# Keys and mixers' results transposed by DMA in a hybrid decoder layer

### What does this kernel compute?

```python
def hgrn2_recurrence(q, logf, k, v, s0):          # per chunk of 64 tokens, per head
    b = jnp.cumsum(logf, axis=2); b_last = b[:, :, -1:]
    qd = q * jnp.exp(b); kd = k * jnp.exp(-b)
    scores = jnp.where(causal, jnp.einsum('bnthk,bnshk->bnhts', qd, kd), 0.0)
    o_intra = jnp.einsum('bnhts,bnshv->bnthv', scores, v)
    k_end = k * jnp.exp(b_last - b)
    ds = jnp.einsum('bnshk,bnshv->bnhkv', k_end, v)       # tokens are contracted
    ...                                                   # s = decay * s + ds; o_inter = qd s
def hgrn2_mixer(...):
    o = rmsnorm(o, gnorm_w) * jax.nn.silu(zg)             # gnorm_w: 128 values, for every head
def decoder_layer(...):
    mod = (jax.nn.silu(c) @ w_ada + b_ada)[:, None, :]
    sh1, sc1, g1, sh2, sc2, g2 = jnp.split(mod, 6, axis=-1)
    h = rmsnorm(x, norm_pre_mix) * (1.0 + sc1) + sh1
    zq, zf, zi, zg, zu, zv = split(h @ w_in)
    oa, s_new = hgrn2_mixer(zq, zf, zi, zg, lb, gnorm_w, s0)
    ob, v_rows = chunk_mlp_mixer(zu, zv, ln_v_g, ln_v_b, w_spatial, b_spatial)
    m = jnp.concatenate([oa, ob], axis=-1) @ w_out        # 1024 x 1024
    x = x + g1 * rmsnorm(m, norm_post_mix)
    h2 = rmsnorm(x, norm_pre_ffn) * (1.0 + sc2) + sh2
    f = (jax.nn.silu(h2 @ w_gate) * (h2 @ w_up)) @ w_down
    return x + g2 * rmsnorm(f, norm_post_ffn), s_new, v_rows
```

### What does the change do?

The keys and the mixers' results are transposed by DMA, issued on SyncE's queue in every round, in place of TensorE's transposes and ScalarE's copies; the half of gnorm_w goes once onto the first half of w_out's rows. The quarters of w_ada are computed two to a bank, in bank 5, and get a third buffer for their loads, one quarter more ahead. The scaling of x's groups and the samples' value rows move to other places in VectorE's order, with the squares of group 1 ahead of the second tile's values on ScalarE. The samples' bias moves into the buffer hSb.

```diff
-            out += [("sc", m), ("kt", m), ("spt", m)]
+            out += [("sc", m), ("spt", m)]
...
-        if m is not None:
-            out.append(("tr", m))
...
-        hS = T("hS", [128, 8, 128], BF16)
+        hSb = T("hSb", [128, 2048], BF16)
...
-        adq_at = [qk[1][:, 0:2048], qk[1][:, 2048:4096]] + [(xS_b, Gbc1_b)[n % 2] for n in range(14)]
+        adq_at = [qk[1][:, 0:2048], qk[1][:, 2048:4096]] + [(xS_b, Gbc1_b, hSb[:])[n % 3] for n in range(14)]
...
+        second_of_pair = lambda sec, k: (sec, k - k % 2 + 1)
...
+            elif nm == "adq":
+                fills[key] = ([5], [bank_drain.get(5)] if key[2] % 2 == 0 else [])
+                bank_drain[5] = e_mq.by(second_of_pair(*key[1:]) + (0,))
+                continue
...
             def state_step(i):
                 out = take("ds", i)
-                e.wait_ge(*e_kc.by(i))
+                e.wait_ge(*l_kt.by(i))
...
             def project_out(i):
                 take("wo", i)
-                e.wait_ge(*e_oT.by(i))
+                e.wait_ge(*l_oT.by(i))
...
-            def keys_out(i):
-                e.wait_ge(*e_kt.by(i))
-                if i > 1:
-                    e.wait_ge(*e_ds.by(i - 1))
-                e.activation(out=ktok_of(i), in_=bankb(b_of("kt", i))[:, 0:512], func=AF.Copy).then_inc(*e_kc.at(i))
...
-            def mixed_out(i):
-                e.wait_ge(*e_tr.by(i))
-                if i != 1:
-                    e.wait_ge(*e_wo.by(before(i)))
-                src = bankb(b_of("tr", i))
-                e.activation(out=oabT_f[:, 0:512], in_=src[:, 0:512], func=AF.Copy, scale=gnh[:, 0:1])
-                e.activation(out=oabT_f[:, 512:1024], in_=src[:, 512:1024], func=AF.Copy).then_inc(*e_oT.at(i))
...
             spatial_values(1)
+            norm_squares("1")
             spatial_values(2)
-            norm_squares("1")
             spatial_values(3)
...
             i_.then_inc(*e_suD.at("bias"))
+            scale("1")
             stats(2)
...
             normed_values(3)
-            scale("1")
             stats(4)
...
+                if r == 2 and s < 5:
+                    scale(NORM_OF_SLOT[s], range(2, 4))
                 if v is not None:
                     scan(*gh)
...
                 if R == 9:
                     decay_q(*gh)
+                    e.wait_ge(*l_wo.by(0))
+                    e.tensor_scalar(out=wO[:, 0:4 * D], in0=wO[:, 0:4 * D], scalar1=gnh[:, 0:1], scalar2=None, op0=ALU.mult).then_inc(*e_suD.at("gw"))
...
-                    if r == 1:
-                        scale(NORM_OF_SLOT[s], range(2, 4))
-                if R in (19, 20):
+                if R == 19:
                     value_rows(v)
-                if R == 20:
-                    scale("B")
...
                 if 8 <= R <= 13:
-                    for n in range(4 + 2 * (R - 8), 6 + 2 * (R - 8)):
-                        e.wait_ge(*e_adq.by(QUARTERS[n - 2]))
+                    for n in range(5 + 2 * (R - 8), min(7 + 2 * (R - 8), 16)):
+                        e.wait_ge(*e_adq.by(QUARTERS[n - 3]))
                         load_quarter(n)
...
+            def keys_transposed(i):
+                e.wait_ge(*e_kf.by(i))
+                if i > 1:
+                    e.wait_ge(*e_ds.by(i - 1))
+                e.dma_start(out=ktok_of(i).rearrange("p (h k) -> p h k", h=4), in_=kf_of(i), transpose=True).then_inc(*l_kt.at(i))
+
+            def mixed_transposed(i):
+                e.wait_ge(*e_on.by(i))
+                e.wait_ge(*e_ob.by(i))
+                if i != 1:
+                    e.wait_ge(*e_wo.by(before(i)))
+                e.dma_start(out=oabT[:], in_=oab[:], transpose=True).then_inc(*l_oT.at(i))
...
-                for j in SEQ_AT.get(R, [])[0:2]:
+                for j in SEQ_AT.get(R, [])[0:1]:
+                    store_s0(j)
+                if m is not None:
+                    mixed_transposed(m)
+                if R < 23:
+                    keys_transposed(R - 6)
+                for j in SEQ_AT.get(R, [])[1:2]:
                     store_s0(j)
                 if x is not None:
                     store_x1(x)
```

More of the change, by code:

```diff
@@ L46 @@
 SEQ_AT = {R: list(range(4 * (R - 21), 4 * (R - 20))) for R in range(21, 25)}
-AFTER_UNIT = {0: [("biasS",), ("sc", 0), ("spt", 0)], 1: [("o", 0)], 2: [("gr", 1)], 3: [("gb", 1), ("gr", 2)], 4: [("gb", 2), ("tr", 0)],
+AFTER_UNIT = {0: [("biasS",), ("sc", 0), ("spt", 0)], 1: [("o", 0)], 2: [("gr", 1)], 3: [("gb", 1), ("gr", 2)], 4: [("gb", 2)],
               6: [("wo", 0)], 9: [("gr", 3)], 10: [("gb", 3)], 11: [("tS", "S2", 0), ("tS", "S2", 1)]}
@@ L121, in pe_order @@
         out += units[0:1]
-        if R == 21:
-            out.append(("kt", 0))
         out += seqs[0:1]
@@ L219, in build_nc @@
         lng = T("lng", [128, 512], F32); lnb = T("lnb", [128, 512], F32)
-        Bias = T("Bias", [128, 2, 512], F32)
+        Bias = T("Bias", [128, 512], F32)
         wsT = T("wsT", [128, 2, 512], BF16)
@@ L252, in build_nc @@
         ktm = [lng[:].bitcast(BF16)[:, k * 512:(k + 1) * 512] for k in range(2)]
-        hS_f = hS[:].rearrange("p k n -> p (k n)")
+        hS_f = hSb[:, 0:1024]
+        hS = hS_f.rearrange("p (k n) -> p k n", k=8)
+        BiasS = hSb[:, 1024:2048].bitcast(F32)
         ktok_of = lambda i: ktok[:] if i else hS_f[:, 0:512]
@@ L299, in build_nc @@
         e_suA = Ev("act_setup", ["colv", "ABt", "cth", "scT", "ws"])
-        e_suD = Ev("dve_setup", ["Ms", "Esel", "ABs", "AB0", "AB4", "AB8", "gnh", "c1", "c2", "ws0", "wr", "rs", "bias", "ws1", "biasS"])
+        e_suD = Ev("dve_setup", ["Ms", "Esel", "ABs", "AB0", "AB4", "AB8", "gnh", "c1", "c2", "ws0", "wr", "rs", "bias", "ws1", "gw", "biasS"])
         e_ada = Ev("pe_ada", [1, 0]); e_adq = Ev("pe_adq", QUARTERS)
@@ L310, in build_nc @@
         l_ada = [Ev("ld_ada%d" % sec, range(2), 16) for sec in range(2)]
-        l_adq = [Ev("ld_adq%d" % k, [q for n, q in enumerate(QUARTERS) if n % 4 == k], 16) for k in range(4)]
+        l_adq = [Ev("ld_adq%d" % k, [q for n, q in enumerate(QUARTERS) if n % 5 == k], 16) for k in range(5)]
         WP = [(F_, 0), (Q_, 0), (F_, 1), (Q_, 1), I_, V_, U_, G_]
@@ L347, in build_nc @@
         e_kx = Ev("pool_kx", PT); e_kf = Ev("pool_kf", TK)
-        e_sc = Ev("pe_sc", TO); e_scm = Ev("dve_scm", TO); e_kt = Ev("pe_kt", made("kt")); e_kc = Ev("act_ktok", made("kt"))
+        e_sc = Ev("pe_sc", TO); e_scm = Ev("dve_scm", TO); l_kt = Ev("ld_ktok", TK, 16)
         e_spt = Ev("pe_spt", TO); e_mx = Ev("dve_mx", TO); e_ob = Ev("pool_ob", TO)
@@ L351, in build_nc @@
         e_o = Ev("pe_o", TO); e_osq = Ev("act_osq", [(i, h) for i in TO for h in range(4)]); e_po = Ev("pool_ro", TO); e_on = Ev("dve_on", TO)
-        e_tr = Ev("pe_tr", TO); e_oT = Ev("act_oabT", TO)
+        l_oT = Ev("ld_oabT", TO, 16)
         e_s0b = Ev("act_s0bf", range(NSAMP)); e_oi = Ev("pe_oi", range(NSAMP)); e_km = Ev("dve_ktm", range(NSAMP))
@@ L374, in build_nc @@
                   "zi": lambda i: e_vt.by(i), "zv": lambda i: e_gv.by(i), "zu": lambda i: e_uu.by(i), "zg": lambda i: e_sg.by(i),
-                  "sc": lambda i: e_scm.by(i), "kt": lambda i: e_kc.by(i), "spt": lambda i: e_mx.by(i), "tr": lambda i: e_oT.by(i),
+                  "sc": lambda i: e_scm.by(i), "spt": lambda i: e_mx.by(i),
                   "ds": lambda i: e_st.by(i), "o": lambda i: e_on.by(i), "wo": lambda i: e_mt.by(("m", i)), "dn": lambda i: e_mt.by(("d", i)),
@@ L416, in build_nc @@
                 bs = [3 + key[1]]
-            elif nm == "ds" and key[1] < 14 or nm == "tr" and 0 < key[1] < 14:
+            elif nm == "ds" and key[1] < 14:
                 bs = [4]
@@ L465, in quarter @@
                 n = QUARTERS.index((sec, k))
-                e.wait_ge(*l_adq[n % 4].by((sec, k)))
+                e.wait_ge(*l_adq[n % 5].by((sec, k)))
                 w = adq_at[n].rearrange("p (k n) -> p k n", k=8)
                 for jj in range(2):
-                    i_ = project(out[:, jj * 17:(jj + 1) * 17], lambda kc: w[:, kc, jj * 128:(jj + 1) * 128], lambda kc: scT[:, kc, :])
+                    i_ = project(out[:, (2 * (k % 2) + jj) * 17:(2 * (k % 2) + jj + 1) * 17], lambda kc: w[:, kc, jj * 128:(jj + 1) * 128], lambda kc: scT[:, kc, :])
                 i_.then_inc(*e_adq.at((sec, k)))
@@ L501, in scores @@
                 i_.then_inc(*e_sc.at(i))
[L503 to L508, removed]
             def spatial(i):
@@ L558, in sequence @@
                 i_.then_inc(*e_sds.at(j))
[L560 to L566, removed]
             def project_out(i):
                 take("wo", i)
-                e.wait_ge(*e_oT.by(i))
+                e.wait_ge(*l_oT.by(i))
                 if i == 1:
-                    e.wait_ge(*l_wo.by(0))
+                    e.wait_ge(*e_suD.by("gw"))
                 for half in range(2):
@@ L680, in pe_program @@
                     e.wait_ge(*e_suD.by("bias"))
```

(45 more changed lines are left out.)

### What did one profiled run look like?

One profiled execution on the slowest core, in us unless ns is written; L12 is line 12 of the kernel. 1 busy time (PEld: TensorE's weight loads), 2 busy tenths in 40 slices (PEclk: granted clock), 3 DMA queues, 4 the chain that ended last, 5 costly groups with the idle time before them and its releaser, 6 DMA issues.

```text
span 982.0 us, 15921 instructions; the slowest of 8 cores (965.4 to 982.0 us)
## 1 busy us (share of the span) xinstructions
PE 853.8 (87%) x5104; PEld 437.0 (45%) x5104; DVE 398.6 (41%) x617; ACT 312.1 (32%) x647; POOL 428.6 (44%) x490
## 2 busy tenths in 40 slices
PE   0478888978998995789798999999999999999995
PEld 0433544534554452444343443444455555554442
DVE  1176477856877867356531321111221221120111
ACT  3114554443456444444223411123221211111010
POOL 3236467767778778334243452133322222201323
PEclk9989899988999998699999999999999999999998
DMA  9999954775551146868939999925248666711232
GB/s 177 154 153 192 193 113 72 130 144 87 87 194 44 44 140 105 132 151 131 211 77 216 137 157 140 92 87 193 86 86 86 65 65 66 70 17 43 101 113 86
DMA packets 158161, 113.89 MB, mean 116 GB/s; under 512 B 94577, under 2 KB 140785, under 8 KB 158082
## 3 DMA queue, kind: packets, MB, share of 16 engines
q0 software_dynamic: 124848, 49.82, 46.2%
q1 hardware_dynamic: 33234, 63.06, 19.9%
HBM read 139.86 MB, written 22.81 MB: 166 GB/s over the span
## 4 chain that ended last, share of the span: by engine, by line
PE 49%; DMA 19%; issue 10%; POOL 8%; DVE 8%; ACT 4%; POOLq 1%; DVEq 0%; ACTq 0%; SPq 0%
PE pp L449 30%; PE pp L617 15%; DMA wI<-w_in 4%; DMA Gbc<-w_ada 4%; DMA tb<-w_gate 3%; DMA qk<-w_up 2%; ACT junk L712 2%; PE pp L639 2%; DMA xa<-xp 2%; POOL xr L1475 2%; DMA qk<-w_gate 2%; PE pp L480 1%; DVE xa L1010 1%; DMA Gbc<-s 1%; DVE mt L1183 1%
## 5 line engine op out<-in xcount | busy, mean ns | idle before, releaser
L449 PE MATMUL pp<-hT,qk 128*128 128x512 bf16 x880 | 202.7, 384 | 12.0 <-DVE scm L1099 7.3
L449 PEld LDWEIGHTS pp<-hT,qk 128*128 128x128 bf16 x880 | 85.1, 99 | 113.7 <-issue 21.5
L449 PE MATMUL pp<-wI,hT 128*128 128x512 bf16 x512 | 117.4, 384 | 9.3 <-DMA wI<-w_in 6.2
L1183 DVE SCALAR_TENSOR_TENSOR mt<-pp,rm,Gbc 128x1024 f32<-128x1024 f32 x34 | 43.5, 1279 | 154.0 <-POOL rm L1362 154.0
L712 ACT ACTIVATE junk<-pp 128x128 bf16<-128x128 f32 (+1 forms) x102 | 53.7, 526 | 159.1 <-PE pp L617 136.3
L1475 POOL TENSOR_TENSOR xr<-mt,xr 128x1024 f32<-128x1024 f32 x34 | 81.1, 2386 | 48.7 <-DVE mt L1183 48.7
L1360 POOL TENSOR_SCALAR rm<-ssm 128x1 f32<-128x1 f32 x34 | 7.8, 228 | 206.0 <-ACT junk L712 206.0
L1213 DVE TENSOR_TENSOR wI<-Pi,pp 128x512 bf16<-128x512 f32 x45 | 31.0, 689 | 139.4 <-ACT Pi L862 139.4
L1213 DVE TENSOR_TENSOR wI<-Pb,pp 128x512 bf16<-128x512 f32 x43 | 29.6, 688 | 135.8 <-ACT Pb L862 135.8
L449 PEld LDWEIGHTS pp<-wI,hT 128*128 128x128 bf16 x512 | 49.7, 99 | 70.2 <-issue 15.0
L1497 POOL DMA_DIRECT2D qk<-w_gate x33 | 29.9, 907 | 114.3 <-PE pp L449 113.7
(11 more groups left out here) (253 smaller groups left out, 1321.4 us busy)
## 6 DMA issues: line engine op xcount, KB each, us to landing
x1d<-xr SPq DMA_DIRECT2D x17, 512.0 KB, 3.2
xr<-x1d SPq DMA_DIRECT2D x17, 512.0 KB, 3.2
qk<-w_gate POOLq DMA_DIRECT2D x33, 256.0 KB, 7.7
xa<-xp SPq DMA_DIRECT2D x16, 512.0 KB, 12.3
xr<-xp SPq DMA_DIRECT2D x16, 512.0 KB, 9.9
xa<-x1d SPq DMA_DIRECT2D x16, 512.0 KB, 7.3
yp<-xr SPq DMA_DIRECT2D x16, 512.0 KB, 2.6
qk<-w_up POOLq DMA_DIRECT2D x22, 256.0 KB, 9.1
```

The lines of the kernel that those rows point to most:

```text
L449: i_ = e.matmul(out, lhsT=lhs(kc), rhs=rhs(kc), start=(kc == 0), stop=(kc == 7))
L1183: e.scalar_tensor_tensor(out=mt[:], in0=pr[:, :], scalar=rm[:, 0:1], in1=Gbc[:, smp, :], op0=ALU.mult, op1=ALU.mult).then_inc(*e_mt.at((ki ...
```

### What were the times without the change?

| | us |
|---|---|
| time, median of 3 runs | 980.04 (978.57 to 1005.17) |
| the profiled execution's own time | 983.67 |
| span of the profiled core (slowest of 8) | 982.0 |
| TensorE busy | 853.8 (87%) |
| VectorE busy | 398.6 (41%) |
| ScalarE busy | 312.1 (32%) |
| GpSimd busy | 428.6 (44%) |
| share of TensorE in the chain that ended last | 49% |
| DMA in that chain | 19% |

### What happened to the run time?

The edit cost 1.4% of the run time.

The change made the kernel slower: 995.04 us median (991.28 to 996.53) beside 980.1 us of before, a ratio of 1.0139 with a 95% interval of 1.0108 to 1.017. Some executions are slow whatever the kernel (1005.17 us once in before), and the ratio leaves them out; the medians alone would give 1.0152. The profiled execution took 991.28 us; the span of its slowest core is 989.7 us, of before 982.0 us.

What follows compares the result with a forecast made beforehand. From 114 to 470 us it took TensorE as nearly always busy, with a VectorE and GpSimd loop of about the same period; 7 + 5 + 6 - 4 = 14 us takes 980 to 966 us, 940 to 1003 in 8 of 10 cases.

Steps and rivals of the forecast that it cites:

- the sum: Whole kernel: 7 + 5 + 6 - 4 = 14 us gained, 980 to 966 us.
- Added: 33 DMA transposes and one scaling, for which I take 4 us off.: SyncE's queue and the scaling of half of w_out: the added work costs 4 us.
- The other side: Tiles' first use of keys: landing 9 us after they are made, TensorE stands 4 us in each of 16; slower, 0.26.
- A third of the transposes' time is won, 7 us, since the loop of VectorE and GpSimd stays.: Tile rounds, 114 to 470 us: a third of the removed transposes' 21.9 us on TensorE is won, 7 us.
- The period: Tile rounds, 114 to 470 us: the loop of VectorE and GpSimd takes some 18.5 us a tile.
- 5 us of the waits for w_ada.: TensorE's 7.9 us waiting for w_ada's quarters: a third buffer and earlier issue give back 5 us.
- Scaling group 1 earlier gives back 6 us of the 27.9 us in which TensorE waits for scaled x.: Transposes of x, waiting 27.9 us: scaling group 1 ahead of two tiles' statistics gives back about 6 us.
- The stage behind stays as it is.: Stage behind the tile rounds: TensorE is bound by its own matmuls there, no change.

### Why was the prediction wrong?

The forecast was 966 us, 14 us faster than before; the kernel became some 15 us slower. That 995 us lies inside the stated range of 940 to 1003 us is owed to the width of the range, since no term of the sum foresaw the loss.

The main cause of the slowdown is one DMA: the first transpose of keys, issued on SyncE's queue right behind 3 MB of loads of x. It landed 23.8 us after its issue, where the median of its kind is 2.4 us, and TensorE stood 14.6 to 18.3 us for it on the eight cores. With that one transpose issued ahead of the loads, the ratio to the kernel before fell from 1.0139 to 1.0023. Half of the late landing remained then (12.3 us); with 2.5 MB of weights on GpSimd's queue held back as well, the transpose landed in 3.2 us, and the lateness moved to the second transpose, which took 13.7 us. The second cause is the scaling of w_out's rows, placed on VectorE behind the middle of round 9: TensorE waited 7.3 us for it, and with the scaling a round earlier the first post-norm (VectorE's step behind the output projection of tile 1) came 4.0 us sooner. With both mended the kernel took 0.9981 (0.9936 to 1.0025) of the time of before. So the gain of 18 us that the sum counted was not there either: by the mean span of the cores 1.7 us were won, and the first post-norm was still 6.2 us later than in before. Below, times from tile to tile are means over the eight cores, and waits are those of the profiled core unless something else is said.

- **"Added: 33 DMA transposes and one scaling, for which I take 4 us off."** This is the step that failed. The first post-norm came 19.8 us later (170.8 us, where it was 151.0), and 13.6 us of that went away when the first transpose of keys and the scaling were issued earlier. The price gave no reason for 4 us and named no place for them. In fact TensorE waited for the keys of tile 1, for those of tile 5 (1.4 to 5.7 us on the eight cores) and for at most 0.8 us elsewhere. Tile 5's keys stood on the queue behind five loads of x, 2.5 MB, with the mixers' results between; no run moved them. What decided was not how long a transpose takes, but what stood ahead of it when it was issued. (The trace has 34 transposes, not 33: 17 of the mixers' results, 16 of the prompt's keys and one of the samples' keys.)
- **The other side, "the keys land late, behind a load on the same queue, 4 us in each of 16 tiles, 1030 us."** The mechanism was the right one, the size and the place were not: on the profiled core it struck once for 17.6 us and once for 4.0 us, not 16 times, since the median of the keys' transposes landed in 2.4 us. The landing time of a load of x, 9.9 us, was taken from the median of the whole run, while the places that mattered were the two where six and five such loads were issued together.
- **"A third of the transposes' time is won, 7 us, since the loop of VectorE and GpSimd stays."** Right that little would be won, and even the third was too much: nothing of it shows. From tile 1 to tile 12 the kernel gained 3.0 us of 228.9, but the one step that holds the wait for w_ada gained 4.8 us, and the other ten together took 1.8 us more (the wait for tile 5's keys among them). With 10.8 us of idle transposes put back on TensorE in those rounds, in the kernel with both causes mended, the same stretch took 0.5 us more. The period was read too short: 228.9 us for eleven tiles are 20.8 us a tile, and 18 us only in the shortest. GpSimd's timeline of one such round in after, 18 us from one forget gate (`fb`) to the next, shows how little room there is on that engine:

```profile
286.46 0.78 POOL L1374 TENSOR_SCALAR fb<-tb,AB 128x512 f32<-128x512 f32 x1
...
294.24 0.23 POOL L1335 TENSOR_SCALAR rm<-ssm 128x1 f32<-128x1 f32 x1 [2.07 <-ACT junk L700]
...
296.77 1.06 POOL L1413 TENSOR_TENSOR kx<-qk,PK 128x512 bf16<-128x512 bf16 x1 [0.33 <-POOL qk L1396]
...
299.13 0.22 POOL L1335 TENSOR_SCALAR rl<-bna 128x1 f32<-128x1 f32 x1 [0.29 <-DVE bna L1120]
...
300.93 1.27 POOL L1437 TENSOR_TENSOR vx<-gv,lng 128x512 bf16<-128x512 f32 x1 [0.86 <-DVE gv L1124]
302.16 2.35 POOL L1450 TENSOR_TENSOR xr<-mt,xr 128x1024 f32<-128x1024 f32 x1
304.50 0.77 POOL L1374 TENSOR_SCALAR fb<-tb,AB 128x512 f32<-128x512 f32 x1
```

  The waits in brackets are 3.6 us of the 18.04 us, and each was ended by ScalarE, VectorE or GpSimd itself, none by TensorE directly; the longest, 2.07 us, is for ScalarE's squares of an output projection, which TensorE makes. That this loop sets the round is read from the trace and not shown; what was tried is only that TensorE's busy time does not.
- **"5 us of the waits for w_ada."** This term was right: the 7.9 us of waits for the load are no longer there, and the step from tile 3 to tile 4, which holds 7.5 of them on the profiled core, fell from 25.7 to 20.9 us, 4.8 us. It was not tried by itself.
- **"Scaling group 1 earlier gives back 6 us of the 27.9 us in which TensorE waits for scaled x."** Wrong place: TensorE's waits, taken by stretches, show that 18.3 us of it is one wait in the first 68 us, for group 0, which the change doesn't touch (18.4 us after). Group 1's own wait, 6.3 us from 68 to 180 us, did go, and 4.5 us for `wsT` (VectorE's spatial weights, which now stand behind this scaling in its order) and 2.3 us for ScalarE's copies took its place; GpSimd's first forget gate of the rounds starts at 117.2 us before and 118.1 us after, so nothing was won. The waits of TensorE from 0 to 68 us, of before:

```profile
PE pp L639 <- DVE xa L1010: 19.3, 4, 18.3
```

  and of after:

```profile
PE pp L627 <- DVE xa L982: 19.4, 4, 18.4
```

- **"The stage behind stays as it is."** Right: from the samples' tile to the end 426.4 us before, 427.2 us after. What the prediction did not see is a gain of 7.1 us in the four rounds with the samples' states (123.1 to 115.9 us); it stays in every variant, with 115.5 to 117.1 us. In before TensorE waits there once for 7.0 to 7.3 us for VectorE's masked scores (`scm`), on each of the eight cores, as this row shows:

```profile
394.85 3.57 PE L449 MATMUL pp<-hT,qk 128*128 128x512 bf16 x8 [7.27 <-DVE scm L1099]
```

  In after that wait is gone, while one for `qkS`, also from VectorE, grew from 1.4 to 5.1 us on the profiled cores. The change moved VectorE's value rows and a scaling of x in just these rounds; that this is the cause was not tried.

The trace of the transposes agrees with what the Trainium skill states in "DMA: Bandwidth & Descriptors", "Queues, rings and completion order", that each DMA engine takes the descriptors of one queue in the order of its ring: the first transpose of keys took 23.8 us behind 3 MB and 12.3 us ahead of them. It also agrees with what the Trainium skill states in "DMA: Bandwidth & Descriptors", "Issuing engines are not separate DMA queues", that transfers issued from different engines run on the same 16 DMA engines and interleave there: with the transpose first on SyncE's queue, and 2.5 MB of weights on GpSimd's queue held back until it had landed, it took 3.2 us.

### What carries over to other kernels?

A small transfer that an engine waits for is priced by what stands ahead of it where it is issued, first on its own queue and then on the DMA engines, not by the median of its kind: look for the places where loads are issued in bulk, and issue the small transfer ahead of them. Work taken off an engine need not be worth its time: here 16.3 us off TensorE won nothing that shows in the rounds they came from. Put idle work back to see what it is worth. Before a wait is counted as a gain, find in which stretch of the run it lies.

### What did the runs show of the hardware?

A DMA transpose within SBUF took 2.4 us from issue to landing in the median for the keys (128x512 bf16) and 3.1 us at the least for the mixers' results (128x1024), with 1.2 us of SyncE's time for such an issue. With a DMA share above 1 the same keys' transpose took 12.3 us at the head of its queue and 23.8 us behind 3 MB, and its issue held SyncE for 5.82 us in the second case.

A wait of TensorE cost more than itself here: while TensorE stood still for the keys in after, its granted clock fell, as the windows view shows (busy time and instructions of PE, PEld, DVE, ACT and POOL, granted clock, DMA share, GB/s):

```profile
116.00:121.00 5.00, 3.27 (x26) 1.53 (x23) 3.23 (x9) 1.41 (x3) 2.86 (x3) 1.00 1.04 240
121.00:126.00 5.00, 0.00 (x0) 0.00 (x0) 1.23 (x2) 0.00 (x0) 1.31 (x2) 0.82 1.05 255
126.00:131.00 5.00, 0.00 (x0) 0.00 (x0) 0.00 (x0) 0.00 (x0) 0.00 (x0) 0.50 1.16 260
131.00:137.00 6.00, 0.17 (x3) 0.20 (x4) 0.00 (x0) 0.00 (x0) 0.00 (x0) 0.50 1.25 145
```

From 126 us on the clock stood at 0.50, the level of 1.2 GHz, after a stretch without a matmul. From 137 to 142 us, with TensorE busy again, it was still 0.57, and the first four matmuls on the keys took 0.59 us, where with the weights' loads held back, and no wait, the same four took 0.39 us.
